# Opening stage of a one-core decoder step: input weights issued first, turning of mixing weights moved behind four product tiles

### What is the reference?

```python
h = rmsnorm(x, p['norm_mix_even'][i])
proj = h @ p['w_in_even'][i]                       # 1024 x 5136
z, xbc, dt_raw, u, v = jnp.split(proj, [s1, s2, s3, s4], axis=-1)
xbc, new_buf = causal_dwconv(xbc, conv_buf, p['ssd_conv_w'][i], p['ssd_conv_b'][i])
xbc = jax.nn.silu(xbc)
...
ws = jnp.where(jnp.tril(jnp.ones((t, t), dtype=bool)), w_s[:, :t, :t], 0.0)
mixed = jnp.einsum('gij,bcjgd->bcigd', ws, vp) + b_s[:, :t].T[None, None, :, :, None]
...
x = x + jnp.concatenate([y, g_out], axis=-1) @ p['w_out_even'][i]
x = x + swiglu(rmsnorm(x, ...), ffn_w_gate, ffn_w_up, ffn_w_down)
# odd layer: x += conformer_conv(rmsnorm(x)); x += moe_swiglu(rmsnorm(x)) with top 2 of 8 experts
```

### What does the change do?

SyncE issues the first block of input weights directly behind the parameters, and behind that block the mixing weights, the old rows and the five small loads. GpSimd issues the state tiles after the second `xbc` tile has been copied, not after x was turned. On TensorE `cols`, `wsT` and `cbufT` move behind the first four `xbc` tiles; the PSUM order follows, and so do the copies out of PSUM, on VectorE (`cols`) and ScalarE (`wsT`, `cbufT`), which now stand ahead of the fifth tile. No work is added or dropped.

```diff
--- before.py
+++ after.py
@@ -103,12 +103,13 @@
     for i in range(6):
         add(("xT", i), ("xT_ready", i + 1))
     add("par", ("par_ready", 2))
-    add("cols", ("cols_ready", 1))
-    for i in range(2):
-        add(("wsT", i), ("wsT_ready", i + 1))
-    add("cbufT", ("cbuf_ready", 1))
     for c in range(XBC):
         add(("xbc", c), ("raw_ready", c + 1))
+        if c == 3:
+            add("cols", ("cols_ready", 1))
+            for i in range(2):
+                add(("wsT", i), ("wsT_ready", i + 1))
+            add("cbufT", ("cbuf_ready", 1))
     add("dt", ("dt_raw", 2))
     for i in range(4):
         add(("crow", i), ("crow_ready", i + 1))
@@ -486,16 +487,6 @@
             dw = i["conf_dw_w"][0].rearrange("k (c p) -> (k c) p", p=P)
             sp.dma_start(prow[:, 2, :], dw[0:128]).then_inc(sem("par_loaded"), 16)
             sp.dma_start(prow[0:120, 3, :], dw[128:248]).then_inc(sem("par_loaded"), 16)
-            sp.dma_start(wsn, i["gmlp_w_s"][0].rearrange("g i j -> i g j")).then_inc(sem("ws_loaded"), 16)
-            sp.dma_start(cbrows, i["state_ssd_conv"][0].rearrange("b k n -> (b k) n")).then_inc(sem("cb_loaded"), 16)
-            sp.dma_start(row16[0:1, 0:8], i["gmlp_w_s"][0, :, 0, 0:1].rearrange("g a -> a g"),
-                          allow_slow_non_contiguous=True).then_inc(sem("row_loaded"), 16)
-            sp.dma_start(row16[0:1, 8:16], i["gmlp_b_s"][0, :, 0:1].rearrange("g a -> a g"),
-                          allow_slow_non_contiguous=True).then_inc(sem("row_loaded"), 16)
-            sp.dma_start(dts[0:HEADS, 0:1], i["ssd_d"].rearrange("a h -> h a"),
-                          allow_slow_non_contiguous=True).then_inc(sem("row_loaded"), 16)
-            sp.dma_start(dbias, i["ssd_dt_bias"].broadcast_to([P, HEADS])).then_inc(sem("dtp_loaded"), 16)
-            sp.dma_start(arep, i["ssd_a_log"].broadcast_to([P, HEADS])).then_inc(sem("dtp_loaded"), 16)
             for s in small_steps + big_steps:
                 n, slot, name, _ = STEP[s]
                 dst = wview(s)
@@ -531,6 +522,16 @@
                 for to, of in pieces:
                     sp.dma_start(to, of).then_inc(sem(name), 16)
                 if n == 0:
+                    sp.dma_start(wsn, i["gmlp_w_s"][0].rearrange("g i j -> i g j")).then_inc(sem("ws_loaded"), 16)
+                    sp.dma_start(cbrows, i["state_ssd_conv"][0].rearrange("b k n -> (b k) n")).then_inc(sem("cb_loaded"), 16)
+                    sp.dma_start(row16[0:1, 0:8], i["gmlp_w_s"][0, :, 0, 0:1].rearrange("g a -> a g"),
+                                  allow_slow_non_contiguous=True).then_inc(sem("row_loaded"), 16)
+                    sp.dma_start(row16[0:1, 8:16], i["gmlp_b_s"][0, :, 0:1].rearrange("g a -> a g"),
+                                  allow_slow_non_contiguous=True).then_inc(sem("row_loaded"), 16)
+                    sp.dma_start(dts[0:HEADS, 0:1], i["ssd_d"].rearrange("a h -> h a"),
+                                  allow_slow_non_contiguous=True).then_inc(sem("row_loaded"), 16)
+                    sp.dma_start(dbias, i["ssd_dt_bias"].broadcast_to([P, HEADS])).then_inc(sem("dtp_loaded"), 16)
+                    sp.dma_start(arep, i["ssd_a_log"].broadcast_to([P, HEADS])).then_inc(sem("dtp_loaded"), 16)
                     sp.dma_start(wdt[:, :].rearrange("p (c n) -> p c n", c=DC),
                                  w_in[:, :, 3072:3088]).then_inc(sem("wdt_loaded"), 16)
                 if n == 2:
@@ -664,7 +665,7 @@
             def load_state(b):
                 pool.dma_start(st[:, b % 4], sdram[:, b]).then_inc(sem(f"st_loaded{b % 4}"), 16)
 
-            pool.wait_ge(sem("xT_ready"), 6)
+            pool.wait_ge(sem("raw_ready"), 2)
             for b in range(4):
                 load_state(b)
             pool.wait_ge(sem("dtrep_ready"), 1)
@@ -781,17 +782,18 @@
             for c in range(DC):
                 square(0, c, SQ0)
             root("norm0", 0)
-            act.wait_ge(sem("wsn_ready"), 1)
-            for k in range(2):
-                filled(act, ("wsT", k))
-                a.activation(wsT[:, 512 * k:512 * (k + 1)], tile(("wsT", k))[:, :], ACT.Copy).then_inc(
-                    sem("wsT_ready"), 1)
-            filled(act, "cbufT")
-            a.activation(cbuf, tile("cbufT")[:, 0:384].rearrange("p (c k) -> p c k", c=XBC), ACT.Copy).then_inc(
-                sem("cbuf_ready"), 1)
 
 
             for c in range(XBC + 2):
+                if c == 4:
+                    act.wait_ge(sem("wsn_ready"), 1)
+                    for k in range(2):
+                        filled(act, ("wsT", k))
+                        a.activation(wsT[:, 512 * k:512 * (k + 1)], tile(("wsT", k))[:, :], ACT.Copy).then_inc(
+                            sem("wsT_ready"), 1)
+                    filled(act, "cbufT")
+                    a.activation(cbuf, tile("cbufT")[:, 0:384].rearrange("p (c k) -> p c k", c=XBC), ACT.Copy).then_inc(
+                        sem("cbuf_ready"), 1)
                 if c < XBC:
                     filled(act, ("xbc", c))
                     a.activation(raw[:, c, 3:3 + T], tile(("xbc", c))[:, 0:T], ACT.Copy).then_inc(sem("raw_ready"), 1)
@@ -1135,8 +1137,6 @@
             v.tensor_copy(par[:, 0:192], tile("par")[:, 0:192]).then_inc(sem("par_ready"), 1)
             v.tensor_copy(par[:, 256:504], tile("par")[:, 256:504]).then_inc(sem("par_ready"), 1)
             v.memset(par[:, 504:512], 0.0).then_inc(sem("par_ready"), 1)
-            filled(dve, "cols")
-            v.tensor_copy(dfe, tile("cols")[:, 0:24]).then_inc(sem("cols_ready"), 1)
             dve.wait_ge(sem("xT_ready"), 6)
             dve.wait_ge(sem("par_ready"), 2)
             norm(0, "norm_mix_even")
@@ -1145,6 +1145,9 @@
             reach()
             for c in range(XBC):
                 dve.wait_ge(sem("raw_ready"), c + 1)
+                if c == 4:
+                    filled(dve, "cols")
+                    v.tensor_copy(dfe, tile("cols")[:, 0:24]).then_inc(sem("cols_ready"), 1)
                 wk = [par[:, 128 + 16 * k + c:129 + 16 * k + c] for k in range(4)]
                 dst = xc[:, c, 0:TP]
                 then(v.tensor_scalar(dst, raw[:, c, 0:TP], wk[0], col("ssd_conv_b", c), ALU.mult, ALU.add))
@@ -1731,28 +1734,29 @@
             for k in range(4):
                 ins = tr(ps[:, P * k:P * (k + 1)], prow[:, k, :], ident[:, :])
             done(ins)
-            pe.wait_ge(sem("esel_ready"), 1)
-            pe.wait_ge(sem("row_loaded"), 48)
-            ps = claim("cols")
-            for c in range(DC):
-                mm(ps[:, c:c + 1], esel[:, c, :], dts[0:HEADS, 0:1], start=True, stop=True)
-            done(mm(ps[:, 8:24], ones[0:1, :], row16[0:1, :], start=True, stop=True))
-            pe.wait_ge(sem("wsn_ready"), 1)
-            for k in range(2):
-                ps = claim(("wsT", k))
-                for j in range(4):
-                    ins = tr(ps[:, P * j:P * (j + 1)], wsn[:, 4 * k + j, :], ident[:, :])
-                done(ins)
-            pe.wait_ge(sem("cb_loaded"), 16)
-            ps = claim("cbufT")
-            for c in range(XBC):
-                ins = tr(ps[:, 24 * c:24 * c + 24], cbrows[:, P * c:P * (c + 1)], ident[0:24, 0:24])
-            done(ins)
 
             for s in range(4):
                 w = weights(("in", 1024 + 512 * s)).rearrange("p (c n) -> p c n", c=DC)
                 for j in range(4):
                     project(("xbc", 4 * s + j), w, P * j, DC, H, ("h_ready", 0) if s + j == 0 else None)
+                if s == 0:
+                    pe.wait_ge(sem("esel_ready"), 1)
+                    pe.wait_ge(sem("row_loaded"), 48)
+                    ps = claim("cols")
+                    for c in range(DC):
+                        mm(ps[:, c:c + 1], esel[:, c, :], dts[0:HEADS, 0:1], start=True, stop=True)
+                    done(mm(ps[:, 8:24], ones[0:1, :], row16[0:1, :], start=True, stop=True))
+                    pe.wait_ge(sem("wsn_ready"), 1)
+                    for k in range(2):
+                        ps = claim(("wsT", k))
+                        for j in range(4):
+                            ins = tr(ps[:, P * j:P * (j + 1)], wsn[:, 4 * k + j, :], ident[:, :])
+                        done(ins)
+                    pe.wait_ge(sem("cb_loaded"), 16)
+                    ps = claim("cbufT")
+                    for c in range(XBC):
+                        ins = tr(ps[:, 24 * c:24 * c + 24], cbrows[:, P * c:P * (c + 1)], ident[0:24, 0:24])
+                    done(ins)
             pe.wait_ge(sem("wdt_loaded"), 16)
             ps = claim("dt")
             wd = wdt[:, :].rearrange("p (c n) -> p c n", c=DC)
```

### Where does the old version spend its time?

The page is one execution under the profiler, slowest core; times in us unless marked ns, Lnnn a source line. Parts: engine busy times, 40 slices in busy tenths (PEclk is TensorE's granted clock), DMA queues, the critical chain, the costliest instruction groups (busy, mean ns, idle before and its releaser), DMA issues.

```text
span 1401.2 us, 18234 instructions
## 1 busy us (share of the span) xinstructions
PE 1351.3 (96%) x7743; PEld 868.3 (62%) x7743; DVE 363.2 (26%) x807; ACT 178.7 (13%) x376; POOL 61.9 (4%) x87
## 2 busy tenths in 40 slices
PE   7999998999999999989999999999999999999976
PEld 6888887888888888758755544434343443444432
DVE  3536885221111006922300020201111011011102
ACT  1231423010001001041200000000000100100002
POOL 2004110000001002000000000000000000000000
PEclk9999999999999999999999999999999999999998
DMA  8538622574547233410899999999999999999994
GB/s 265 202 123 275 222 91 91 180 208 127 174 144 230 77 120 120 128 43 16 314 399 403 401 397 399 394 403 400 398 399 391 403 393 404 387 374 405 391 403 197
DMA packets 169667, 381.49 MB, mean 272 GB/s; under 512 B 7661, under 2 KB 63517, under 8 KB 169531
## 3 DMA queue, kind: packets, MB, share of 16 engines
q1 hardware_dynamic: 161571, 358.96, 69.2%
q0 software_dynamic: 3184, 11.40, 2.6%
q10 hardware_dynamic: 4834, 9.99, 2.2%
HBM read 372.41 MB, written 9.01 MB: 272 GB/s over the span
## 4 chain that ended last, share of the span: by engine, by line
PE 87%; DVE 6%; DMA 4%; SPq 1%; ACT 1%; issue 1%; ACTq 0%; DVEq 0%
PE ps L1703 29%; PE ps L2166 14%; PE ps L2231 12%; PE ps L2181 8%; PE ps L2191 4%; DVE region L1407 3%; PE ps L1921 3%; PE ps L2242 2%; PE ps L1712 2%; DMA region<-in_moe_w_gate_dram 2%; DMA big<-in_moe_w_down_dram 1%; PE ps L2123 1%; PE ps L2085 1%; DMA big<-in_w_in_even_dram 1%; PE ps L2208 1%
## 5 line engine op out<-in xcount | busy, mean ns | idle before, releaser
L1703 PE MATMUL ps<-big 128*128 128x264 f32 x1376 | 311.9, 388 | 2.3 <-DMA big<-in_w_in_even_dram 2.3
L1703 PEld LDWEIGHTS ps<-big 128*128 128x128 f32 x1376 | 262.1, 191 | 48.2 <-DMA big<-in_w_in_even_dram 2.5
L2166 PE MATMUL ps<-big,region 128*64 128x384 f32 (+3 forms) x1200 | 217.7, 459 | 7.6 <-DMA big<-in_moe_w_up_dram 4.6
L2166 PEld LDWEIGHTS ps<-big,region 128*64 128x64 f32 (+1 forms) x1200 | 115.4, 147 | 105.4 <-issue 61.5
L1703 PE MATMUL ps<-region,big 128*128 128x264 f32 x704 | 162.4, 391 | 3.7 <-ACT region L965 3.7
L2231 PE MATMUL ps<-big,region 128*64 128x512 f32 (+1 forms) x608 | 156.1, 604 | 2.2 <-DMA big<-in_moe_w_down_dram 1.6
L1703 PEld LDWEIGHTS ps<-region,big 128*128 128x128 f32 x704 | 135.2, 193 | 27.6 <-issue 4.1
L2181 PE MATMUL ps<-big,region 128*64 128x384 f32 (+1 forms) x720 | 111.0, 460 | 0.0
L2231 PEld LDWEIGHTS ps<-big,region 128*64 128x64 f32 (+1 forms) x608 | 50.1, 144 | 93.7 <-issue 90.0
L2181 PEld LDWEIGHTS ps<-big,region 128*64 128x64 f32 x720 | 51.3, 137 | 56.6 <-issue 49.0
L1618 DVE TENSOR_TENSOR region<-region,ps 128x384 f32<-128x384 f32 (+1 forms) x24 | 12.2, 520 | 227.0 <-PE ps L2166 227.0
(11 more groups left out here) (366 smaller groups left out, 1048.9 us busy)
## 6 DMA issues: line engine op xcount, KB each, us to landing
big<-in_moe_w_up_dram SPq DMA_DIRECT2D x48, 1536.0 KB
big<-in_moe_w_gate_dram SPq DMA_DIRECT2D x40, 1536.0 KB
big<-in_moe_w_down_dram SPq DMA_DIRECT2D x40, 1536.0 KB
big<-in_w_in_even_dram SPq DMA_DIRECT2D x10, 2048.0 KB
big<-in_moe_w_gate_dram SPq DMA_DIRECT2D x16, 1024.0 KB
big<-in_moe_w_up_dram SPq DMA_DIRECT2D x16, 1024.0 KB
big<-in_moe_w_down_dram SPq DMA_DIRECT2D x16, 1024.0 KB
region<-in_moe_w_gate_dram SPq DMA_DIRECT2D x8, 1536.0 KB
```

The costliest lines, as they stand in the source:

```text
L1703: ins = mm(ps[:, 0:T], w[:, c, cols:cols + P], src[:, c, :], start=c == 0, stop=c == nk - 1)
L2166: ins = mm(out, xg[:, 4 * j + c, 0:cap], w[:, c, r, :], start=j + c == 0, stop=j + c == 4)
```

### What were the times without the change?

| | |
|---|---|
| time, median of 3 runs | 1404.65 us |
| profiled execution, its own time | 1402.96 us |
| its span | 1401.2 us |
| PE / DVE / ACT / POOL busy | 96% / 26% / 13% / 4% |
| mean granted TensorE clock | 0.988 |
| PE line 1703 (tiles with weights in `big`), share of the chain that ended last | 29% |

### Did it help?

Change in run time: +0.26%.

The changed kernel took 1407.75 us in the median of eight executions, the kernel before 1403.92 us in the median of eight on the same chip: ratio 1.0026, 95% interval 1.0014 to 1.0038. (One of the eight took 2852.88 us, twice as long; it counts as slow and is left out of the ratio and of all that follows.) The profiled execution of the changed kernel took 1407.64 us, that of before 1402.96: 4.68 us between the two traces compared here. TensorE runs the same number of matmuls as before, 7743.

What follows compares the result with a forecast made beforehand. The prediction took TensorE to bound the kernel where the change acts: 4.3 us of added line less a 3.6 us earlier start is 0.7 us slower, about 1.2 weighted over clock drops, giving 1405.8 us, range 1402.3 to 1408.5.

Steps and rivals of the forecast that it cites:

- The price of the line: On TensorE between the fourth and fifth tile: the moved small work adds 4.3 us to a full stream.
- The earlier start: At the first product tile: weights there by 20.53 us, then the normalised rows bind; it starts about 3.6 us earlier.
- The sum and the verdict: Whole kernel: 4.3 - 3.6 = 0.7 us slower, weighted with the clock about 1.2; chance 0.88 within 0.3%.
- strongest way to slower: Opening: the clock drops in both places and delayed state tiles hold up a weight load, 1409 us; slower has chance 0.07.
- The clock in the opening: First product tiles: half speed lost about 1.9 us before; that loss is expected again or in part.
- three outcomes: Clock drops before the first and fifth tiles: none, 1.2 us faster; one, 0.7 slower; two, 2.6 slower.
- The change's loads as a cause: Opening, rival raised for the experiments: reordered loads or late state tiles themselves cost the time, about 1407.5 us; no chance given.

Runs made afterwards that it cites:

- the warmed kernel: Changed kernel plus unread matmuls where TensorE waits: 16 before x lands, 7 between the parameters and the first product tile; 1402.60 us, ratio 0.9988.

### Why was the prediction right, and what it left out?

**The main cause.** The change moves two amounts that nearly cancel, and most of what was measured beyond them is where TensorE's half-speed stretches fell in the executions at hand. In the three traces of the changed kernel the product for dt, the first landmark behind the change, starts at 84.83, 82.92 and 84.83 us (mean 84.2); in the two of the kernel before at 83.68 and 84.30 (mean 84.0). In the two profiled executions that were compared first, 4.68 us apart, 1.15 us had arisen by then, and 3.36 more arose between there and a second landmark, the output product at about 240 us, in code that the change leaves alone: half speed at 87 to 94 us, longer than before, cost 1.66 us, half speed at 111 to 118, where before was at full, 3.30, and a stretch that only before had, at 220 to 224, gave 1.60 back. In the next execution of the same changed kernel both drops were absent, that part took 155.67 us instead of 160.41, and the whole 1400.87 us. Timed three times against the kernel before, the changed kernel came to 1.0026, 1.0021 and 0.9999; weighted with their 7, 10 and 12 executions that is 1.0013, about 1.8 us.

**The price of the line: right.** The forecast put the small TensorE work that now stands between the fourth and fifth tile at 4.3 us; it took 4.23 at full speed. With that move alone, on the old order of loads, the kernel took 1.0044 of the time before, and its product for dt, the first landmark behind the change, stood 3.4 to 4.0 us late: next to nothing gained, nearly all of it paid.

**The earlier start: right in kind, its size not one number.** The forecast had the weights in place by 20.5 us, the norm as what binds, and the first tile 3.6 us earlier, near 20.9. It started at 21.68, 19.76 and 20.23 us, so 2.8 to 4.8 us earlier than 24.51. What moves it is the beginning: the sums of squares for the norm took 5.38 us in the first of these executions and 3.80 in the two others. Before, the first tile waited for its weights until 24.5 us and hid that; the changed kernel hands it on. The forecast took the sums' end as fixed, from an execution where they took 5.24 us. With 5.38, and the input x landing 0.33 us later, the tile came 0.8 us later than forecast; with 3.80 it came 0.7 to 1.1 us earlier. The forecast also left out GpSimd: the mixing weights, now loaded behind the first block, are masked while VectorE scales. In the third execution the mask (18.70 to 19.80 us by its row) and the first piece of the scaling ran side by side, and that piece took 1.40 us instead of 0.48, 0.92 us on the first tile; in the second it took 0.64; in the first the mask was over in time.

**The sum and the verdict: right, the first number in part by luck.** The forecast was 0.7 us slower without a change in the clock, 1.2 us with it, within 0.3%. The dt product says +0.2 us in the mean of the traces, the ratios +1.8 us in their weighted mean. The first measurement, 1407.75 us, lies in the range (1402.3 to 1408.5), 1.95 us above the 1405.8; against the 1403.92 of the kernel before beside it that is 3.8 us and not 1.2, and its interval reaches 1.0038. In the trace behind it the forecast's terms measured 4.23 us for the line less 2.83 for the start, 1.40, and the first tiles lost some 0.25 us less to the clock than before: 1.15 us at the dt product. The rest came from drops that the forecast did not have; six of the 29 single executions of the changed kernel took more than 1409 us, outside the range. The forecast's strongest way to slower, state tiles that hold up a weight load, did not happen: the twelve tiles behind the small work ran in 42.99 us without a wait.

**The clock in the opening: partly right.** The forecast expected the loss that it read from before, 1.9 us on the first tiles, again, in whole or part. (Its row gives rather 2.2: a clock of 0.59 from 28 to 29 us means half speed until 28.8 and not 28.2.) The four tiles took 16.16 us twice and 15.97 once, where the same number of matmuls takes 14.24 later at full speed: 1.7 to 1.9 us. It gave a second drop behind the small work as one of three outcomes: it came in one of the three traces, where the next twelve tiles took 44.63 us instead of 42.99.

**The clock behind the opening: missed.** The forecast let the clock act only up to the fifth tile. The larger part of the profiled difference, 3.36 of 4.68 us, came from half speed behind it, which in two further executions of the changed kernel was absent or shorter. It did come back with 16 unread matmuls ahead of the opening (160.41 us between the landmarks once more, 1407.50 us), and a long drop at that place also met the kernel before with unread matmuls in its waits (159.02). So the pattern is not the change's alone. In eleven traces this part took 155.7 us three times, 157.0 to 157.3 five times, 159.0 once and 160.4 twice: it moves in steps of 1.4 to 1.9 us, with the time at half speed in it.

**The change's loads as a cause: not needed for the sum, but not free.** With the new order of loads alone and the small work in front, the kernel took 1.0020: the small work then waited 3.25 us for loads that now stand behind the weights, and ran mostly at half speed, 6.6 us for what took 4.3. The move of the small work alone lost more, 1.0044. The two halves of the change need each other, and the new order also brings the mask beside the scaling.

**What stays open.** What makes the loss of about 0.1% that is left in the mean. Two of the three intervals (1.0014 to 1.0038 and 1.0007 to 1.0036) lie wholly above 1, the third (0.9985 to 1.0014) does not, and by the dt product only 0.2 us of it have arisen. From there to the output product the three traces of the changed kernel need 157.7 us in the mean and the two of before 157.1: too few to say whether the change meets more of the drops. With unread matmuls in the opening's waits the changed kernel took 0.9988 and the kernel before 0.9994, level; with only one half of them the changed kernel took 1.0008 and 0.9997, beside 0.9999 with none on the same chip. These don't tell which half-speed stretch matters. No run moved the mask away from the scaling, so its price is read from traces alone.

### What carries over to other kernels?

Work that TensorE does while it waits for a load is free; moved behind the wait it has its full price, here 4.2 us, so an earlier start has to beat the work that it pushes into the stream, not only be earlier. When two kernels differ by a few tenths of a per cent, compare two landmarks, one right behind the change and one far behind, in two or three traces of each: a difference that arises where the code is the same, and changes sign in the next trace, isn't shown to be the change's. A wait at a fixed time also hides what varies ahead of it; whoever takes the wait away gets the variation. And a load that is put back also moves the work that other engines do on it: look at what that work will then run beside.

### What did the hardware show that was not expected?

- The beginning varies by itself. The sums of squares of one and the same kernel took 5.38, 3.80 and 3.80 us in three executions, and the kernel before had 5.24 and 5.73. The clock rows give 1.00 for that stretch (12 to 15 us) in the first traces of both kernels, yet single matmuls of it took up to 781 ns beside a median of 388. Where the sums took 5.49 us in the warmed kernel, the clock row of 12 to 15 us shows 0.62, so a half-speed stretch is the likely reading in the others too (780 ns are twice 388). The Trainium skill, "TensorE: Matmul & The Clock Gate", section "Part 1: The HAM clock gate", says that the number of slow matmuls at a kernel's start varies from run to run with the gate's phase, the gate being what lets the clock through at full or half rate. The traces agree that it varies, with 3.80 to 5.38 us for the same sums; none shows the phase.
- The clock drops behind small work even without a pause. TensorE was busy without a gap through the small work of the changed kernel's third execution (36.2 to 40.4 us), and then stood at 0.50 from 41 to 43 us, on full product tiles. In the first two executions the same small work was followed by full speed.
- GpSimd's mask and VectorE's scaling got in each other's way. The mask of the mixing weights took 1.10 us. In the four traces where it was still running well into the first piece of the scaling, that piece took 0.64, 0.95, 0.97 and 1.40 us, and each time it ended 0.28 us after the mask; in the others it took about 0.49. VectorE's reciprocal beside the same mask kept its 1.80 us. So some pairs of operations of the two engines wait for each other and others don't; these traces show no more than these two.
- Small loads queue behind a large one of the same issuer. The mixing weights (512 KB) landed 4.5 us after their issue when they went ahead of the 2 MB block, and 10.0 us behind it; SyncE itself was held for 3.42 us on the old rows. The Trainium skill, "DMA: Bandwidth & Descriptors", section "Queues, rings and completion order", says that each DMA engine takes the descriptors of a ring in order; these two landings agree.
